# Two expert tables side by side, fetched 8 KB per rank, dots and products along the gather, and a reordered answers' chain

### What is the reference?

```python
def _peer(h, w_query, subkeys, u_tab, v_tab):
    ...
    top_s, top_pos = lax.top_k(cand, PEER_TOPK)
    eidx = jnp.take_along_axis(cidx, top_pos, axis=-1)
    gate = jax.nn.softmax(top_s, axis=-1)
    ...
        ue = u_tab[eb]
        act = jax.nn.gelu(jnp.einsum('td,thkd->thk', xb, ue).astype(jnp.float32))
        coef = (gb * act).astype(v_tab.dtype)
        return jnp.einsum('thk,thkd->td', coef, v_tab[eb])
```

### Which lines change?

Host side, the two tables are laid side by side (`uv`, 2048 columns), so that one index fetches the u row and the v row together. The ring has 14 pairs of slots, and a pair is freed by its product. The last two ranks are fetched as four 4 KB gathers, both u rows first, with indices that VectorE makes (`ENDS`). Gelu and coefficients go by chunks of four ranks, the last two chunks of two. In the answers' chain the 32 own columns of `kq`, `r1`, `x` and `r0` are TensorE's loaded operand and the 128 columns move, each followed by a transpose (`kqt`, `r1t`, `xt`, `r0t`); the orders of the jobs change, the scaling `rr` goes from VectorE to GpSimd, `vtok` 1 goes to VectorE, `h2t` transposes X and multiplies by the gains (`fgt`) on the way out, and some warming matmuls are gone.

```diff
-        ("w6",), ("vb", 3), ("kc",), ("p6",), ("kct",), ("s", 0), ("s", 1), ("kq",), ("lq",), ("half", "kvv", 1),
-        ("r1",), ("kvv", 1), ("sc",), ("s", 2), ("s", 3), ("x",), ("vtok", 0), ("vtok", 1), ("pt", 0), ("pt", 1),
-        ("r0",), ("pct",), ("pt", 2), ("pt", 3), ("og",), ("o",), ("y", 0), ("ot",), ("y", 1), ("h2t",)] + routed
+        ("w6",), ("vb", 3), ("kc",), ("kq",), ("p6",), ("kqt",), ("lq",), ("kct",), ("s", 0), ("s", 1), ("half", "kvv", 1),
+        ("r1",), ("s", 2), ("s", 3), ("r1t",), ("kvv", 1), ("sc",), ("vtok", 0), ("vtok", 1), ("x",), ("pt", 0), ("xt",), ("pt", 1),
+        ("r0",), ("pt", 2), ("r0t",), ("pct",), ("pt", 3), ("og",), ("o",), ("ot",), ("y", 0), ("y", 1), ("h2t",)] + routed
...
-RING = W_COLS // D
+RING = W_COLS // (2 * D)
...
-SLOTS = [*range(8, 16), *range(4), *range(16, 20), *range(4, 8), *range(20, RING)]
+ALL = HH * TOPK
+SPLIT = ALL - 2
+CHUNKS = [(i, i + 4) for i in range(0, ALL - 4, 4)] + [(ALL - 4, SPLIT), (SPLIT, ALL)]
+SLOTS = [4, 5, 6, 7, 0, 1, 8, 9, 2, 3, *range(10, RING)]
 UNITS_IN = {0: 1, 1: 2, FEW: 3, TOPK: 4, TOPK + FEW: 5}
 
...
-        def ring(g):
-            lo = SLOTS[g % RING] * D
+        def ring(g, table):
+            lo = (2 * SLOTS[g % RING] + table) * D
             return W[:, lo:lo + D]
+
+        def pair(g):
+            lo = 2 * SLOTS[g % RING] * D
+            return W[:, lo:lo + 2 * D]
...
+                elif kind == "rr":
+                    pool.wait_ge(s["rr_ready"], T + 1)
+                    for u in range(2 * T, 2 * T + 2):
+                        g.tensor_tensor(SM[u], SM[u], rr[:, u:u + 1].to_broadcast([P, S]), ALU.mult).then_inc(s["pn_ready"], 1)
...
-            for n in range(2 * HH * TOPK):
-                t = n % (HH * TOPK)
+            for n in range(SPLIT):
                 if n in UNITS_IN:
                     pool.wait_ge(s["rows_ready"], UNITS_IN[n])
-                if n == TOPK:
+                if n == FEW:
                     full(pool, "q", 1)
-
                 if n >= RING:
-                    m = n - RING
-                    if m < HH * TOPK:
-                        pool.wait_ge(s["dots_ready"], m + 1)
-                    else:
-                        pool.wait_ge(s["vdone"], m - HH * TOPK + 1)
-                g.indirect_dma_start(ring(n), None, dram["u" if n < HH * TOPK else "v"],
-                                     bass.IndirectOffsetOnAxis(EROW[:, t:t + 1], 0)).then_inc(row_in[n % RING], 16)
+                    pool.wait_ge(s["vdone"], n - RING + 1)
+                g.indirect_dma_start(pair(n), None, dram["uv"], bass.IndirectOffsetOnAxis(EROW[:, n:n + 1], 0)).then_inc(row_in[n % RING], 16)
+            rows_of = dram["uv"].rearrange("e (k d) -> (e k) d", k=2)
+            pool.wait_ge(s["ends_ready"], 1)
+            for n in range(SPLIT, ALL):
+                pool.wait_ge(s["vdone"], n - RING + 1)
+                g.indirect_dma_start(ring(n, 0), None, rows_of, bass.IndirectOffsetOnAxis(ENDS[:, 0, n - SPLIT:n - SPLIT + 1], 0))\
+                    .then_inc(last_in[n - SPLIT][0], 16)
+            for n in range(SPLIT, ALL):
+                g.indirect_dma_start(ring(n, 1), None, rows_of, bass.IndirectOffsetOnAxis(ENDS[:, 1, n - SPLIT:n - SPLIT + 1], 0))\
+                    .then_inc(last_in[n - SPLIT][1], 16)
 
...
                     for h in range(GH):
-                        last = mm(b[:, h * OWN:(h + 1) * OWN], CV[:, h, P:S], QC[:, h], start=True, stop=True)
+                        last = mm(b[rows(h), 0:P], QC[:, h], CV[:, h, P:S], start=True, stop=True)
                     end(last)
...
-                    evacuated(pe, "kq")
+                    evacuated(pe, "kqt")
                     for h in range(GH):
-                        last = mm(b[:, h * OWN:(h + 1) * OWN], TI[:, 1, h], DU[:, h], start=True, stop=True)
+                        last = mm(b[rows(h), 0:P], DU[:, h], TI[:, 1, h], start=True, stop=True)
...
 
                     pe.wait_ge(s["qd_ready"], 1)
                     evacuated(pe, "kc")
+                    pe.wait_ge(s["nr1_ready"], 1)
                     for h in range(GH):
-                        if h == 0:
-                            mm(b[:, 0:OWN], CV[:, 0, 0:P], QD[:, 0], start=True, stop=False)
-                            evacuated(pe, "r1")
-                        else:
-                            mm(b[:, h * OWN:(h + 1) * OWN], CV[:, h, 0:P], QD[:, h], start=True, stop=False)
-                        last = mm(b[:, h * OWN:(h + 1) * OWN], KX[:, h], NR1[:, h], start=False, stop=True)
-                    end(last)
+                        mm(b[rows(h), 0:P], QD[:, h], CV[:, h, 0:P], start=True, stop=False)
+                    for h in range(GH):
+                        last = mm(b[rows(h), 0:P], NR1[:, h], KX[:, h], start=False, stop=True)
+                    end(last)
+                elif kind in ("kqt", "r1t", "xt", "r0t"):
+                    evacuated(pe, kind[:-1])
+                    transposes(b, [TURN[kind[:-1]]])
                 elif kind == "r0":
-                    evacuated(pe, "x")
+                    evacuated(pe, "xt")
                     for h in range(GH):
-                        last = mm(b[:, h * OWN:(h + 1) * OWN], TI[:, 0, h], D0[:, h], start=True, stop=True)
+                        last = mm(b[rows(h), 0:P], D0[:, h], TI[:, 0, h], start=True, stop=True)
                     end(last)
                 elif kind == "og":
-                    pe.wait_ge(s["rt_ready"], 1)
+                    evacuated(pe, "r1t")
                     for t in range(NT):
                         evacuated(pe, "vtok", t)
                     for h in range(GH):
                         mm(b[rows(h), 0:GD], RT1[:, h], VB[:, 1, h], start=True, stop=False)
-                    evacuated(pe, "r0")
+                    evacuated(pe, "r0t")
                     for h in range(GH):
                         last = mm(b[rows(h), 0:GD], RT0[:, h], VB[:, 0, h], start=False, stop=True)
...
                 elif kind == "ot":
-                    fill(b)
-                    warm(b, 3)
                     pe.wait_ge(s["oc_gdn"], 1)
...
                 elif kind == "h2t":
-                    warm(b, 4)
-                    pe.wait_ge(s["xf_ready"], 1)
-                    transposes(b, [XF[:, f * P:(f + 1) * P] for f in range(2)])
+                    warm(b, 2)
+                    evacuated(pe, "y", 1)
+                    transposes(b, [X[:, f * P:(f + 1) * P] for f in range(2)])
...
 
-                    for t in range(HH * TOPK):
-                        n = HH * TOPK + t
-                        pe.wait_ge(s["coef_ready"], t // CHUNK + 1)
-                        pe.wait_ge(row_in[n % RING], 16 * (n // RING + 1))
-                        for j in range(JJ):
-                            last = mm(b[rows(j), 0:YW], COEFZ[:, t], ring(n)[:, j * YW:(j + 1) * YW],
-                                      start=t == 0, stop=t == HH * TOPK - 1)
-                        last.then_inc(s["vdone"], 1)
+                    for c, (lo, hi) in enumerate(CHUNKS):
+                        pe.wait_ge(s["coef_ready"], c + 1)
+                        for n in range(lo, hi):
+                            if n < SPLIT:
+                                pe.wait_ge(row_in[n % RING], 16 * (n // RING + 1))
+                            else:
+                                pe.wait_ge(last_in[n - SPLIT][1], 16)
+                            for j in range(JJ):
+                                last = mm(b[rows(j), 0:YW], COEFZ[:, n], ring(n, 1)[:, j * YW:(j + 1) * YW],
+                                          start=n == 0, stop=n == ALL - 1)
+                            last.then_inc(s["vdone"], 1)
                 if kind in ("vb", "kx", "kvv", "own", "gq", "h1") and not opens:
...
                 A(gate, gate, ACT.Exp, scale=xrs).then_inc(s["route_exp"], 1)
-            for i in range(HH * TOPK // CHUNK):
-                act.wait_ge(s["dots_ready"], CHUNK * (i + 1))
-                cols = slice(i * CHUNK, (i + 1) * CHUNK)
-                A(GELU[:, cols], DOTS[:, cols], ACT.Gelu_apprx_tanh).then_inc(s["gelu_ready"], 1)
+            for lo, hi in CHUNKS:
+                act.wait_ge(s["dots_ready"], hi)
+                A(GELU[:, lo:hi], DOTS[:, lo:hi], ACT.Gelu_apprx_tanh).then_inc(s["gelu_ready"], 1)
 
...
-                    link(v.tensor_tensor(rr[:, two], rr[:, two], SG.rearrange("p (g b) -> p b g", b=3)[:, 1 + T], ALU.mult))
-                    for u in range(2 * T, 2 * T + 2):
-                        v.tensor_scalar(SM[u], SM[u], rr[:, u:u + 1], None, ALU.mult).then_inc(s["pn_ready"], 1)
+                    v.tensor_tensor(rr[:, two], rr[:, two], SG.rearrange("p (g b) -> p b g", b=3)[:, 1 + T], ALU.mult)\
+                        .then_inc(s["rr_ready"], 1)
                 elif kind == "y":
                     full(dve, *job)
                     dve.wait_ge(load_in["x"], 16)
                     release(v.tensor_tensor(X, X, b[:, 0:YW], ALU.add), *job)
```

(89 more changed lines are left out.)

16 lines of the change are left out of this document (8 added, 8 removed), and 2 rows, old and new, of the table vector.

### Where does the old version spend its time?

One profiled execution on the slowest core, in us unless ns is written; L12 is line 12 of the kernel. 1 busy time (PEld: TensorE's weight loads), 2 busy tenths in 40 slices (PEclk: granted clock), 3 DMA queues, 4 the chain that ended last, 5 costly groups with the idle time before them and its releaser, 6 DMA issues.

```text
span 243.7 us, 3894 instructions; the slowest of 8 cores (236.6 to 243.7 us)
## 1 busy us (share of the span) xinstructions
PE 156.7 (64%) x1474; PEld 104.2 (43%) x1474; DVE 126.0 (52%) x396; ACT 52.9 (22%) x122; POOL 78.3 (32%) x96
## 2 busy tenths in 40 slices
PE   8899999999979999988983000000000555567784
PEld 8688989988646678875641000000000101111120
DVE  0541677979970269361159889998687200000000
ACT  2334535264243556270111020000000000000000
POOL 5000002393010000100027777777777777000000
PEclk9999999999997998999998555555555555555555
DMA  6999999999999999999107999999999999999821
GB/s 134 291 325 321 351 295 341 285 305 233 307 285 304 275 298 217 345 262 280 53 3 176 324 343 307 330 327 342 329 323 331 352 333 331 325 321 324 293 92 36
DMA packets 18162, 67.31 MB, mean 276 GB/s; under 512 B 2016, under 2 KB 2656, under 8 KB 17632
## 3 DMA queue, kind: packets, MB, share of 16 engines
q1 hardware_dynamic: 8928, 33.51, 46.1%
q0 software_dynamic: 9216, 33.56, 42.0%
HBM read 66.93 MB, written 0.13 MB: 275 GB/s over the span
## 4 chain that ended last, share of the span: by engine, by line
DMA 37%; PE 35%; DVE 11%; POOL 9%; issue 6%; ACT 1%; SPq 0%; DVEq 0%
DMA W<-in_v,E 25%; POOL W L581 8%; DMA W<-in_u,E 8%; PE PS L632 6%; PE PS L679 5%; DMA W<-in_xkv 3%; PE PS L624 2%; PE PS L837 2%; PE PS L674 2%; PE PS L894 2%; PE PS L690 2%; PE PS L911 2%; PE PS L743 1%; PE PS L602 1%; DVE E L1127 1%
## 5 line engine op out<-in xcount | busy, mean ns | idle before, releaser
L934 PE MATMUL PS<-W,E 128*32 128x256 f32 x256 | 34.7, 630 | 75.4 <-DMA W<-in_v,E 75.2
L934 PEld LDWEIGHTS PS<-W,E 128*32 128x32 f32 x256 | 7.5, 139 | 102.1 <-issue 101.1
L1548 DVE SCALAR_TENSOR_TENSOR E<-W,PS 128x1024 f32<-128x1024 f32 x32 | 37.7, 1218 | 5.2 <-DMA W<-in_u,E 5.0
L581 POOL DMA_INDIRECT W<-in_u,E x32 | 30.2, 944 | 13.1 <-issue 8.8
L581 POOL DMA_INDIRECT W<-in_v,E x32 | 30.2, 944 | 9.8 <-issue 7.9
L1554 DVE TENSOR_TENSOR E<-X,PS 128x256 f32<-128x256 f32 x1 | 0.4, 420 | 50.1 <-PE PS L934 50.1
L501 POOL TENSOR_TENSOR E<-E,MHALF 128x1 f32<-128x1 f32 (+4 forms) x8 | 6.6, 822 | 57.9 <-DVE E L1443 14.2
L679 PE MATMUL PS<-W,E 128*128 128x256 f32 x64 | 16.5, 413 | 0.0
L674 PE MATMUL PS<-E,W 128*128 128x256 f32 x64 | 15.0, 386 | 0.5 <-ACT E L1059 0.5
L632 PE MATMUL PS<-E,W 128*128 128x256 f32 x64 | 14.4, 381 | 0.0
L1059 ACT ACTIVATE E<-PS 128x256 f32<-128x256 f32 (+5 forms) x23 | 8.6, 400 | 25.9 <-PE PS L602 11.1
(11 more groups left out here) (271 smaller groups left out, 250.9 us busy)
## 6 DMA issues: line engine op xcount, KB each, us to landing
W<-in_wq SPq DMA_DIRECT2D x16, 512.0 KB, 7.8
W<-in_own SPq DMA_DIRECT2D x8, 524.0 KB, 6.8
W<-in_w SPq DMA_DIRECT2D x8, 512.0 KB, 7.9
W<-in_wout SPq DMA_DIRECT2D x8, 512.0 KB, 8.2
W<-in_gk SPq DMA_DIRECT2D x3, 1024.0 KB, 16.5
W<-in_kv SPq DMA_DIRECT2D x1, 2048.0 KB, 21.6
W<-in_gq SPq DMA_DIRECT2D x4, 512.0 KB, 6.3
W<-in_xkv SPq DMA_DIRECT2D x3, 520.0 KB, 9.3
```

Source lines behind the costliest of these rows:

```text
L581: g.indirect_dma_start(ring(n), None, dram["u" if n < HH * TOPK else "v"], bass.IndirectOffsetOnAxis(EROW[:, t:t + 1], 0)).then_inc(row_in ...
L934: last = mm(b[rows(j), 0:YW], COEFZ[:, t], ring(n)[:, j * YW:(j + 1) * YW], start=t == 0, stop=t == HH * TOPK - 1)
L1548: v.scalar_tensor_tensor(four(JUNK[t % 2]), four(ring(t)), 1.0, PS[:, k:k + JJ, 0:YW], ALU.mult, ALU.mult, accum_out=DOTS[:, t:t + 1]).the ...
```

### How long did it take before?

| what | value |
|---|---|
| time, median of 3 | 246.66 us |
| the profiled execution's own time | 245.91 us |
| its span, slowest core (core 6) | 243.7 us (cores: 236.6 to 243.7) |
| busy: PE / PE weight loads / VectorE | 156.7 / 104.2 / 126.0 us |
| busy: ScalarE / GpSimd | 52.9 / 78.3 us |
| hardware queue (weights) | 8928 packets, 33.51 MB |
| software queue (gather) | 9216 packets, 33.56 MB |
| chain of waits, by engine | DMA 37%, PE 35%, DVE 11%, POOL 9% |
| dot of one rank, L1548 | 1218 ns, x32 |
| Gelu of eight ranks, L1106 | 209 ns, x4 |
| XF product, L1507, and last addition, L1554 | 0.43 and 0.42 us |
| matmuls of the products, L934 | 34.7 us busy, x256; 75.2 us idle for DMA |

### Faster or slower?

The kernel now needs 4.8% less time.

The changed kernel takes 234.5 us (median of 10 runs, 232.44 to 236.01) where the kernel before takes 248.44 us (median of 10 runs, 244.6 to 250.09): a ratio of 0.9517, 95% interval [0.9456, 0.9578], or 12.0 us of 248.44. In some executions one die or both run at a lower clock and a few per cent longer, and every ratio and every mean over several executions here leaves these out, while the medians of times do not. The profiled execution took 235.52 us, its slowest core (core 0) spans 233.3 us.

The account below looks back on a forecast made before the run. Bound by the weight stream up to 122 us, then from 126.4 us by the 33.56 MB gather at 335 GB/s. 246.7 - 1.5 (fill) - 3 (rate) + 0.5 (tail) - 1 (front) gives 241.7 us; range 236.5 to 246.5.

Parts of the forecast that it names:

- the gather: From 126.4 us on: same 33.56 MB, engines saturated at 335 GB/s; fill, rate and what follows the last landing count.
- The end of the stream: Drain, 232 to 238 us: read only for a busy engine's speed, 25 GB/s against 21 in full stream; no gain forecast.
- The rate: Gather's full stream: packets go from 4 KB to 8 KB, only 3% of about 105 us, 3 us off.
- The tail: After the last landing: last two ranks' dot, Gelu and coefficients, and rank 30's matmuls possibly behind, 0.5 us on.
- The earlier fill: Start of the gather: half as many GpSimd issues, 1 MB each, so the stream fills sooner, 1.5 us off.
- The ring of 14 pairs: Gather's slots: chunks of four leave about eight pairs, some 25 us, in flight; no stall expected.
- The front: Answers' chain before the gather: XF product and half a warming stretch off, four transposes added; net 1 us off.

Follow-up runs that it names:

- the trace with two tables: The changed kernel with each rank fetched as two 4 KB gathers from the separate u and v tables: 250.07 us against 246.37 for the kernel before.
- two kernels on one chip that differ in front and ring length: The change with the gather of before (ring 28), 241.39 us; the kernel before with its ring cut to 14, 247.0 us; both against 246.37.

### Why was the prediction wrong?

**The outcome.** Forecast were 241.7 us and a range of 236.5 to 246.5; measured were 234.5 us against 248.44, ratio 0.9517 [0.9456, 0.9578]. The direction was right, the size was not: the ratio is 12.0 us where 5.0 were forecast. The main cause of the gain is the gather of both tables' rows as one row of 8 KB: with the gather's part of the change alone the kernel took 238.62 us against 247.23 (0.9647 [0.954, 0.9754]), about 8.7 us. The reordered answers' chain alone took 241.39 against 246.37 (0.9795 [0.9661, 0.9929]), about 5 us. The product of the two ratios is 0.945, close to the whole.

**The step that failed: the gather.** The prediction gave it 1.5 us for an earlier filled stream and 3 us for a rate 3% higher, and took 0.5 us back at the end: 4.0 us net. The end of the stream, where the DMA engines ran dry one after another, got no term. The time from the first gather's issue to the end of the core (the stage below) fell by 8.1 us, from a mean of 116.0 to 107.9 us. The packets of the two traces, the kernel before and the changed one, split this, as means over the eight cores. The full rate is that between 50 and 20 us before the gather's last packet; what the first 12 us and the last 20 us moved less than that rate is given as time lost:

| term of the gather | said, us | before, us | after, us | gained, us |
|---|---|---|---|---|
| all bytes at the full rate (329 and 342 GB/s) | 3 | 102.1 | 98.0 | 4.1 |
| lost in the first 12 us | 1.5 | 4.3 | 3.6 | 0.7 |
| lost in the last 20 us, the drain | nothing | 4.6 | 1.1 | 3.5 |
| from the last packet to the end | -0.5 | 4.2 | 4.3 | -0.1 |

So the term put at nothing is the one that failed: 3.5 us. The rate was a little undersized. Runs confirm it: with rows side by side fetched as 4 KB the stage took 111.7 us on cores 0 to 3, with rows of 8 KB 107.7 (107.9 on the same chip, with the old answers' chain), so packets of 8 KB and half the issues are worth 4.0 us.

**What was missed: the end of the stream.** The prediction used the drain of the kernel before (DMA share 0.20 from 232 to 238 us) only to read the speed of a lone engine, and gave it no term of its own, as if it had to stay. The same trace would have priced it: from 224 to 240 us core 6 moved 324, 260, 96 and 38 GB/s, which is 2.9 MB and 8.6 us at its 335 GB/s, so 7.4 of 16 us were lost there (4.6 us on the mean core). That drain is the sum of a drift: the 16 DMA engines counted in one gather within 1 us at the beginning and within 10 to 16 us at the end, and when the fast ones are through, the slow ones finish alone at a small share of the bandwidth. In the changed kernel the 16 stay within 3 to 4 us, and the stream stops within 4 us.

**What ended it.** With the new order kept (u and v rows of a rank in turn, 14 pairs of slots), 4 KB rows from two tensors had a drift up to 15.1 us and a stage of 115.1 us; the same 4 KB gathers from rows that lie side by side had 4.9 us and 111.7. So 3.4 us come from where the rows lie; by the packets 1.6 of them are drain, 0.9 rate and 0.8 the time behind the last packet. Stacking the tables in one tensor with the rows 64 MB apart brought the drift back (19.8 us, 114.3), so it is not a matter of one tensor. Halving the queue of the kernel before did not end it either (drift up to 16.9 us, ratio 1.0069 [1.002, 1.0119]). The new order by itself is worth 116.2 - 115.1 = 1.1 us, which is within the spread between cores. Each stage is that of one trace, and the kernels with 4 KB rows ran on three chips; the kernel before took 238.8 to 240.8 us on cores 0 to 3 of the same three, so the chips are not what separates them. What property of the address holds the engines together, the neighbour or the 8 KB spacing of the rows, and by which part of the memory path, stays open. The Trainium skill (DMA: Bandwidth & Descriptors, "Latency and other measured facts") says that two of the 16 engines are usually slower, with the rings of GpSimd's descriptors as its best guess. The records here do not name the engines; but with the same number of descriptors the drift went from 15.1 to 4.9 us by the address of the rows, which that guess by itself does not explain.

**The rate is near a ceiling.** 8 KB rows gave 342 to 346 GB/s in the full stream, 4 KB rows 315 to 338 on the cores whose stream never stood still (windows 170:200). That little more than these 4% was to be had is argued, not shown. The Trainium skill (DMA: Bandwidth & Descriptors, "Bandwidth") puts a core's share at about 358 GB/s when both cores of a memory domain stream; the windows 170:200 and 200:220 of no core here are above it (346 at most). That the limit is shared shows at the end: with the new gather alone, the last core to finish (core 3) reached 414 GB/s from 224 to 228 us of its span, when core 2 had its last row at 224.0 us of its own.

**The tail, said to be 0.5 us longer.** It came out at 0.1 us on the mean core and 0.8 to 1.0 on the slowest. On the slowest core before, 1.12 us of matmuls followed the last landing. After, the last gather is issued at 206.4 us and lands 22.2 us later, at 228.6, and the matmuls end at 230.7: 2.1 us, 1.0 us longer. Eight ranks waited for their coefficients, since those of a chunk of four are made two dots late, and ran as one block of 5.48 us.

**The earlier fill, said to be 1.5 us.** It was 0.7 us in the changed kernel and 1.4 us with the new gather alone (2.9 us lost in the first 12 us against 4.3). The prediction read a slow fill out of 45 GB/s from 122 to 130 us, but the first gather of that core was issued at 126.4 us, so more than half of that stretch lies ahead of the gather. And GpSimd's issues were not the limit. The first 12 us from the first issue, core 6 before and core 0 after:

```profile
126.40:138.40 12.00, 3.40 (x46) 1.79 (x38) 10.54 (x67) 1.07 (x3) 8.65 (x9) 0.77 0.75 203
```

```profile
124.90:136.90 12.00, 3.44 (x46) 1.81 (x38) 10.54 (x67) 1.07 (x3) 8.65 (x9) 0.71 0.75 218
```

GpSimd (the fifth pair of numbers) issued 9 gathers in both. Each asked for twice the bytes, and 218 in place of 203 GB/s arrived.

**The ring of 14 pairs, said not to stall.** Right with 8 KB rows: the DMA share stays at 0.99. But it was close. With two gathers per rank the dots began 44 to 48 us after the first gather on cores 4 to 7 in place of 19 to 20, all 14 pairs were out, GpSimd waited 21.1 us for a product, and the stream fell to 6 GB/s for 6 us. The three kernels with this stall took 250.07 and 250.63 us, and 246.03 us with the rows side by side. With one gather per rank the dots began 19 to 27 us after it. In the kernel before the same delay (29 to 40 us on cores 0 to 3) had cost little: these cores' stage was 116.2 us against 115.7 on the others. A u slot needed only its dot to be freed, not a product. With the ring of the kernel before cut to 14 slots, so that GpSimd stopped after 14 issues, the delay fell to 21 to 27 us. In the trace with two tables VectorE's small instructions wait for about one GpSimd issue each (1.17 to 1.22 us of idle time, issues 1.21 to 1.25 us apart). The Trainium skill (SBUF — State Buffer, "Who interferes with whom") has these two engines exclude each other at a shared pair of ports, but excepts a reduction, and a TENSOR_REDUCE waited 1.22 us here like the others; so the ports alone may not explain it, and the cause is not settled.

**The front, said to be 1 us.** Mean of the first gather's issue: 123.5 and 122.5 us in the two first traces, 1.0 us; 124.3 and 120.7 us between two kernels on one chip that differ in front and ring length, 3.6 us; by the time of the front alone 5 us, interval 1.7 to 8.4. Over all eight traces the five kernels with the new front have a mean of 121.0 us and the three with the old one 124.2, so the front is worth 3.2 us, and this term too was mis-sized. With the 8.1 us of the gather that makes 11.3 of the 12.0 us. The sign and the reasons held (two output products back to back, the gain product and half of the warming off the chain: from the first output product to the queries 6.25 us on the slowest core after, 8.17 before), the size was taken too small. The median of before itself moved from 246.66 (3 runs, from which the forecast started) to 248.44 us (10 runs), which is 1.8 us of the 13.9 us between the medians; the ratio and its 12.0 us are free of it.

### What carries over to other kernels?

When a stream ends with the DMA share fading over several microseconds, give that drain a term of its own: divide the bytes left by the full rate, and ask what would keep the engines in step (here 3.5 us on the mean core, 7.4 in sight on the slowest). Rows that are fetched by the same index belong side by side in memory: it halved issues and packets (4.0 us), and the place of the rows ended the drift (3.4 us). It also halved the issues that VectorE's routing ran beside (21 to 27 us for the routing on the delayed die in place of 25 to 48). When one slot is freed only by the last of a chain of consumers, look at how late the first consumer can start, not at the mean rate.

### What did the hardware show unexpectedly?

- The 16 DMA engines of a core drift apart by 5 to 17 us over a gather of 100 us in rows of 4 KB from two tensors, or 11 to 20 us from stacked tables, and by under 5 us when the rows of a pair are neighbours, with the same size and number of packets.
- An issue of 128 rows costs GpSimd 937 ns for rows of 4 KB and of 8 KB alike.
- The same routing instructions of VectorE (about 17 us busy) take 19 to 20 us on one die and 21 to 48 us on the other while GpSimd issues gathers, the longer the more gathers are issued. It was cores 0 to 3 in the first two traces and cores 4 to 7 in the six later ones.
